# Blocks of the next dense unit issued in the last steps of four attentions (two-block transformer kernel, one core)

### What does this kernel compute?

```python
# first block: dilated attention and gated delta rule side by side, from one projection
proj = h @ w_in                       # (512 x 1024) @ (1024 x ...)
out_a = gated_deltanet(qa, ka, va, gate_a, beta_a, alpha_a, ...)
out_b = dilated_attention(qb, kb, vb, rel_bias)
x = x + rmsnorm(concat([out_a, out_b]) @ w_out)
x = x + rmsnorm((silu(h @ w_gate) * (h @ w_up)) @ w_down)
# second block, even layer: differential attention and neighbourhood attention from one h (768 tokens)
#   p = softmax(q1 k1) - lam * softmax(q2 k2);  out = p @ v
#   neighbourhood: softmax(q k * scale + bias) @ v over 8x16 windows and 256 context tokens
# then concat @ w_out_e, gated feed-forward
# second block, odd layer: grouped-query attention (8 heads, 2 key heads) and Hyena from one h
#   proj = h @ w_in_o; gqa_attend(...); Hyena uses columns of the same projection (w_hy)
# then concat @ w_out_o, gated feed-forward
```

### Which lines change?

In steps N to N+3 of each attention, TensorE also issues blocks of the dense unit that comes next: 2, 1, 1, 0 blocks of the gates after dil; 1, 1, 1, 0 of the first w_na_qk unit after diff (512 + 256 columns); 1, 1, 1, 0 of the first w_out_e unit after na (512 + 256 columns); 2, 2, 2, 0 of the first w_hy unit after gqa. The units begin later with the blocks that are left. Before the first such block TensorE waits until the scores of pair N-2 have been read, since the dense sums use their PSUM banks. For w_out_e, whose first two units go block by block together, the three blocks of the second unit are issued by themselves after the attention.

```diff
-def unit_products(k, pe, bank, u, hi, lo, blocks, widths, ready=None):
+def unit_products(k, pe, bank, u, hi, lo, blocks, widths, ready=None, at=(0, DT)):
     slot = u % SPLITS
-    for b in range(blocks):
+    for b in range(at[0], min(at[1], blocks)):
...
-    last.then_inc(k.unit_done, 1)
+    if at[1] >= blocks:
+        last.then_inc(k.unit_done, 1)
...
+    def place_free(self, pe):
+        biased = self.pairs[-2]["bias"] is not None
+        pe.wait_ge(self.maxed if biased else self.exps, 2 * self.nth(len(self.pairs) - 1))
...
-    def tensor(self, pe, begun=0):
+    def tensor(self, pe, begun=0, beside=None):
         N = len(self.pairs)
         for p in range(N + 4):
             first = 1 if self.pairs[0]["joined"] else 2
             if 3 <= p < N + 3:
                 self.turn(pe, p - 3, 0, first)
             if begun <= p < N:
                 self.score(pe, p)
+            if p >= N and beside is not None:
+                if p == N:
+                    self.place_free(pe)
+                beside(p - N)
             if p < 3:
                 wide_products(self.k, pe, self.fill[p])
             if 3 <= p < N + 3:
...
             self.turn(pe, p - 3, self.closing(p - 3))
             if begun <= p < N:
                 self.score(pe, p)
+            if p >= N and beside is not None:
+                if p == N:
+                    self.place_free(pe)
+                beside(p - N)
...
+GATES_BESIDE = (2, 1, 1, 0)
+
+def gates_beside(k, pe, first, end):
     slot = FIRST["w_gdn_gates"] % SPLITS
-    pe.wait_ge(k.lo_done, FIRST["w_gdn_gates"] + 1)
-    pe.wait_ge(k.sem("norm_lo"), 2 * DT)
-    for b in range(DT):
+    if first == 0:
+        pe.wait_ge(k.lo_done, FIRST["w_gdn_gates"] + 1)
+        pe.wait_ge(k.sem("norm_lo"), 2 * DT)
+    for b in range(first, end):
...
-    last.then_inc(k.unit_done, 1)
+    if end == DT:
+        last.then_inc(k.unit_done, 1)
...
+NA_BESIDE, HY_BESIDE, MIX_E_BESIDE = (1, 1, 1, 0), (2, 2, 2, 0), (1, 1, 1, 0)
+
+def unit_beside(k, pe, name, lo, at, widths):
+    if at[0] == 0:
+        pe.wait_ge(k.lo_done, FIRST[name] + 1)
+    if at[1] > at[0]:
+        unit_products(k, pe, 0, FIRST[name], k.h_hi, lo, DT, widths, at=at)
...
-    k.pairs["dil"].tensor(pe)
+    k.pairs["dil"].tensor(pe, beside=lambda n: gates_beside(k, pe, *spans(GATES_BESIDE)[n]))
...
-    k.pairs["diff"].tensor(pe)
-    na_project(k).tensor(pe, k.lo2, stored=k.pairs["diff"].all_stored())
-    k.pairs["na"].tensor(pe)
+    k.pairs["diff"].tensor(pe, beside=lambda n: unit_beside(k, pe, "w_na_qk", k.lo2, spans(NA_BESIDE)[n], (S, CTX)))
+    na_project(k).tensor(pe, k.lo2, stored=k.pairs["diff"].all_stored(), done=sum(NA_BESIDE))
+    mix_e = lambda at, units: first_units(k, pe, "w_out_e", k.h_hi, k.mix_lo, (S, CTX), mix_lower("mix_e"), slice(*at),
+                                          MIX_E_ORDER, units=units)
+    k.pairs["na"].tensor(pe, beside=lambda n: mix_e(spans(MIX_E_BESIDE)[n], (0,)))
     pe.wait_ge(*k.pairs["na"].stored_to(23))
-    first_units(k, pe, "w_out_e", k.h_hi, k.mix_lo, (S, CTX), mix_lower("mix_e"), order=MIX_E_ORDER)
+    mix_e((0, sum(MIX_E_BESIDE)), (1,))
+    mix_e((sum(MIX_E_BESIDE), DT), (0, 1))
...
-    k.pairs["gqa"].tensor(pe, 1)
+    k.pairs["gqa"].tensor(pe, 1, lambda n: unit_beside(k, pe, "w_hy", k.lo2, spans(HY_BESIDE)[n], (S,)))
     dense_tensor(k, pe, "w_hy", 12, k.h_hi, k.lo2, (S,), k.sem("hy_taps_done"), behind=lambda j: hy_project_tensor(k, pe, j),
-                 stored=k.pairs["gqa"].all_stored())
+                 stored=k.pairs["gqa"].all_stored(), done=sum(HY_BESIDE))
```

More of the change, by code:

```diff
@@ L1 @@
 import collections
+import itertools
 import concourse.bass as bass
@@ L291, in unit_products, with first_units @@
             col += n
-    last.then_inc(k.unit_done, 1)
-def first_units(k, pe, name, hi, lo, widths, ready, at=slice(0, DT), order=range(DT), banks=(0, 2)):
+    if at[1] >= blocks:
+        last.then_inc(k.unit_done, 1)
+def first_units(k, pe, name, hi, lo, widths, ready, at=slice(0, DT), order=range(DT), banks=(0, 2), units=range(SPLITS)):
     u0 = FIRST[name]
@@ L301, in first_units @@
         pe.wait_ge(ready[0], ready[1] + n + 1)
-        for i in range(SPLITS):
+        for i in units:
             slot = (u0 + i) % SPLITS
@@ L313, in first_units, with dense_tensor @@
                 last.then_inc(k.unit_done, 1)
-def dense_tensor(k, pe, name, tiles, hi, lo, widths, evac, ready=None, nbuf=4, behind=None, banks=(0, 2, 4, 6), stored=None):
+def dense_tensor(k, pe, name, tiles, hi, lo, widths, evac, ready=None, nbuf=4, behind=None, banks=(0, 2, 4, 6), stored=None, done=0):
     v0 = FIRST[name]
@@ L331, in dense_tensor @@
             pe.wait_ge(k.lo_done, v0 + j + 1)
-        unit_products(k, pe, banks[j % nbuf], v0 + j, hi, lo, DT, widths, ready if j == 0 else None)
+        unit_products(k, pe, banks[j % nbuf], v0 + j, hi, lo, DT, widths, ready if j == 0 else None, (done if j == 0 else 0, DT))
         if behind is not None:
@@ L654, in __init__, with tensor @@
         self.slots = slots
-    def tensor(self, pe, lo, ready=None, stored=None):
+    def tensor(self, pe, lo, ready=None, stored=None, done=0):
         k, n = self.k, self.tiles
@@ L672, in tensor @@
                         pe.wait_ge(k.lo_done, u + 1)
-                    unit_products(k, pe, 2 * (i % 3), u, k.h_hi, lo, DT, widths)
+                    unit_products(k, pe, 2 * (i % 3), u, k.h_hi, lo, DT, widths, at=(done if i == 0 else 0, DT))
             elif i < n + self.units:
@@ L2173, in dil_project_scalar @@
     split_ahead(k, s, FIRST["w_dil_v"] + 4 + SPLITS)
-def gdn_project_tensor(k, pe):
+GATES_BESIDE = (2, 1, 1, 0)
+def gates_beside(k, pe, first, end):
     slot = FIRST["w_gdn_gates"] % SPLITS
-    pe.wait_ge(k.lo_done, FIRST["w_gdn_gates"] + 1)
-    pe.wait_ge(k.sem("norm_lo"), 2 * DT)
-    for b in range(DT):
+    if first == 0:
+        pe.wait_ge(k.lo_done, FIRST["w_gdn_gates"] + 1)
+        pe.wait_ge(k.sem("norm_lo"), 2 * DT)
+    for b in range(first, end):
         w = slice(b * GATES, (b + 1) * GATES)
@@ L2184, in gdn_project_tensor @@
                         (k.h_hi[:, b, 0:S], k.lo1[:, b, 0:S]), b == 0, b == DT - 1)
-    last.then_inc(k.unit_done, 1)
+    if end == DT:
+        last.then_inc(k.unit_done, 1)
+def gdn_project_tensor(k, pe):
+    gates_beside(k, pe, sum(GATES_BESIDE), DT)
     def behind(j):
@@ L3160, in load_hyena, with spans @@
         sp.dma_start(b[name], d[src]).then_inc(k.sem(landed), 16)
+NA_BESIDE, HY_BESIDE, MIX_E_BESIDE = (1, 1, 1, 0), (2, 2, 2, 0), (1, 1, 1, 0)
+def spans(counts):
+    ends = list(itertools.accumulate(counts))
+    return list(zip([0] + ends[:-1], ends))
+def unit_beside(k, pe, name, lo, at, widths):
[3 more added lines that the diff above has]
+        unit_products(k, pe, 0, FIRST[name], k.h_hi, lo, DT, widths, at=at)
 def tensor_program(k, pe):
```

### Where does the old version spend its time?

One profiled execution on the slowest core, in us unless ns is written; L12 is line 12 of the kernel. 1 busy time (PEld: TensorE's weight loads), 2 busy tenths in 40 slices (PEclk: granted clock), 3 DMA queues, 4 the chain that ended last, 5 costly groups with the idle time before them and its releaser, 6 DMA issues.

```text
span 2489.3 us, 37832 instructions
## 1 busy us (share of the span) xinstructions
PE 2428.1 (98%) x14711; PEld 1984.4 (80%) x14711; DVE 1511.5 (61%) x2120; ACT 974.4 (39%) x1541; POOL 829.9 (33%) x446
## 2 busy tenths in 40 slices
PE   8999999999999999998999999999999999999999
PEld 6778877888886877776888888888887757788887
DVE  6765756458567975696366866644777487424242
ACT  4566643232225554357242122122256332423232
POOL 2533033544441221233223323232224322354443
PEclk9999999999999999999999999999999999999999
DMA  6222023445431101130123433322321111233222
GB/s 247 85 68 77 3 68 127 144 144 178 143 131 39 51 26 33 55 75 2 60 93 111 160 125 129 118 94 95 125 68 50 52 68 51 85 110 102 93 101 85
DMA packets 78682, 228.53 MB, mean 92 GB/s; under 512 B 21568, under 2 KB 23616, under 8 KB 77898
## 3 DMA queue, kind: packets, MB, share of 16 engines
q1 hardware_dynamic: 65176, 177.12, 21.6%
q10 hardware_dynamic: 13362, 49.40, 5.9%
HBM read 224.37 MB, written 2.12 MB: 91 GB/s over the span
## 4 chain that ended last, share of the span: by engine, by line
PE 85%; DVE 7%; issue 4%; ACT 3%; POOL 2%; DMA 0%; SPq 0%; DVEq 0%; POOLq 0%; ACTq 0%
PE ps L273 23%; PE ps L274 23%; PE ps L275 22%; PE ps L1098 2%; PE ps L1061 2%; POOL w_lo L3099 1%; PE ps L1079 1%; PE ps L854 1%; DVE rstd L753 1%; PE ps L356 1%; PE ps L354 1%; PE ps L355 1%; PE ps L871 1%; PE ps L466 1%; PE ps L2871 1%
## 5 line engine op out<-in xcount | busy, mean ns | idle before, releaser
L3099 POOL TENSOR_TENSOR w_lo<-ring,w_hi 128x1024 fp32r<-128x1024 f32 x288 | 703.9, 2444 | 1170.0 <-ACT w_hi L266 667.4
L273 PE MATMUL ps<-act_hi,w_hi 128*128 128x512 f32 x2280 | 842.5, 370 | 4.7 <-DVE act_lo_mixer L587 2.4
L275 PE MATMUL ps<-act_hi,w_lo 128*128 128x512 f32 x2280 | 828.4, 363 | 0.0
L274 PE MATMUL ps<-act_lo_ffn,w_hi 128*128 128x512 f32 (+1 forms) x1408 | 513.0, 364 | 0.0
L273 PEld LDWEIGHTS ps<-act_hi,w_hi 128*128 128x128 f32 x2280 | 429.1, 188 | 93.3 <-issue 16.4
L275 PEld LDWEIGHTS ps<-act_hi,w_lo 128*128 128x128 f32 x2280 | 428.2, 188 | 71.9
L266 ACT CAST w_hi<-ring 128x1024 fp32r<-128x1024 f32 (+1 forms) x167 | 172.6, 1034 | 662.3 <-PE ps L275 613.2
L1456 ACT CAST w_hi<-ring 128x1024 fp32r<-128x1024 f32 (+1 forms) x132 | 137.6, 1043 | 457.3 <-PE ps L275 457.3
L1348 DVE SCALAR_TENSOR_TENSOR ada_place<-ada_place 128x1024 f32<-128x1024 f32 x180 | 284.8, 1582 | 25.2 <-DMA ada_place<-in_w_ada 10.3
L274 PEld LDWEIGHTS ps<-act_lo_ffn,w_hi 128*128 128x128 f32 x1408 | 265.1, 188 | 41.0
L273 PE MATMUL ps<-hidden_hi,w_hi 128*128 128x512 f32 x704 | 256.6, 364 | 1.8 <-DVE hidden_lo L1539 1.5
(11 more groups left out here) (446 smaller groups left out, 3313.8 us busy)
## 6 DMA issues: line engine op xcount, KB each, us to landing
ring<-in_w_ffn SPq DMA_DIRECT2D x204, 512.0 KB, 3.3
ada_place<-in_w_ada ACTq DMA_DIRECT2D x90, 512.0 KB, 4.2
ring<-in_w_gdn SPq DMA_DIRECT2D x16, 512.0 KB, 3.2
ring<-in_w_hy SPq DMA_DIRECT2D x12, 512.0 KB, 3.3
ring<-in_w_dil_qk SPq DMA_DIRECT2D x8, 512.0 KB, 8.8
ring<-in_w_out SPq DMA_DIRECT2D x8, 512.0 KB, 3.3
ring<-in_w_diff_qk SPq DMA_DIRECT2D x8, 512.0 KB, 3.2
ring<-in_w_na_qk SPq DMA_DIRECT2D x8, 512.0 KB, 3.3
```

What stands on the lines that cost most here:

```text
L273: pe.matmul(out, w[0], x[0], start=start, stop=False)
L274: pe.matmul(out, w[0], x[1], start=False, stop=False)
L275: return pe.matmul(out, w[1], x[0], start=False, stop=stop)
L3099: pool.tensor_tensor(k.w_lo[:, a % SPLITS, :], k.ring[:, a % SLOTS, :], k.w_hi[:, a % SPLITS, :].bitcast(F32), ALU.subtract).then_inc(k.lo ...
```

### How long did it take before?

| | |
|---|---|
| time, median of 3 runs | 2491.18 us (2490.26 to 2491.74) |
| the profiled execution | 2491.1 us, span of its instructions 2489.3 us |
| TensorE busy | 2428.1 us, 98% of the span |
| TensorE weight loads | 1984.4 us (80%, under the matmuls) |
| VectorE, ScalarE, GpSimd busy | 61%, 39%, 33% |
| granted TensorE clock | 0.997 of full speed over the span |
| chain that ended last | TensorE 85%, VectorE 7%, issue 4%, ScalarE 3%, GpSimd 2% |

### What happened to the run time?

About level: a run takes 0.43% less time than it did.

The changed kernel took 2480.18 us (median of 6 runs, 2478.19 to 2483.62) against 2490.70 us (median of 6, 2488.24 to 2491.74) before: a ratio of 0.9957, with a 95% interval of 0.9947 to 0.9967. That is 10.5 us faster. The forecast was 2484.0 us, with a range of 2482.4 to 2487.6 us: the direction was right, and the gain was larger than the range allowed. The profiled execution took 2480.38 us, with a span of 2478.6 us.

The account below looks back on a forecast made before the run. TensorE, busy 98% of the span, was taken to bound the kernel. Filling its holes was to gain 3.2 (gqa) + 2.6 (na) + 0.5 (diff) + 0.9 (dil) = 7.2 us, giving 2484.0 us, range 2482.4 to 2487.6.

Parts of the forecast that it names:

- The bound: Whole kernel: TensorE, busy 98% of the span, sets the time; in the four tails it idles 8.58 us awaiting other engines.
- Grouped-query attention, forecast 3.2 us: Last steps of gqa: two blocks (1.36 us) fill each of three holes of about 1.1 us, gaining 3.2 us.
- neighbourhood attention, 2.6 us: Last steps of na: one block of 1.05 us meets each hole of about 0.95 us, gaining 2.6 us.
- Differential and dilated attention, forecast 0.5 and 0.9 us: Last steps of diff and dil: smaller holes, partly elsewhere than the blocks; changes cost perhaps 0.1 us each; gains 0.5 and 0.9.
- The blocks delay copies, and the holes come back: Attention tails: delayed transposes and sums lose 0.7 us in each of twelve steps, giving 2491.5 us; within 0.2% 0.17, slower 0.03.

### Why was the forecast right in direction and too small in size?

The change made the kernel 10.5 us faster (2490.70 to 2480.18 us). The main cause is that dense blocks now run while TensorE used to wait, in the last steps of the four attentions (their tails). The traces give 9.0 us for it: 1.8 us each in the dilated and the differential attention, 2.5 us in the neighbourhood attention and 3.0 us in the grouped-query attention. When the same blocks were done there, thrown away and done again in their old place, 13.2 us of extra matmuls cost 4.2 us; the other 9.0 us fitted into time that TensorE had not used before.

- **The bound.** The forecast said that TensorE sets the time and stands still in these steps only for copies and scaled probabilities of the other engines. That held: after the change the records list no idle time of TensorE in any of the four stretches, and the gain was carried to the end, since the traces keep their distance through all dense stages behind, except where the granted clock differs.
- **Grouped-query attention, forecast 3.2 us; neighbourhood attention, 2.6 us.** The holes were three in each, of about 1.1 and 0.95 us, and a block or two stood in each. Measured: 3.0 and 2.5 us. With the blocks in these two tails alone the kernel took 2484.97 us, 5.2 us less than the kernel before, and the trace showed 5.5 us in the tails. These terms were right within 0.2 us each; both gains stayed below the idle time that was listed there (3.40 and 2.84 us).
- **Differential and dilated attention, forecast 0.5 and 0.9 us. This is the step that failed.** The forecast took the idle time of the records (0.87 and 1.47 us) as the most that could be had, and took off 0.37 and 0.57 us for changes between transposes and dense blocks and for blocks that stand beside the holes. Measured: 1.8 us in each, also when these two tails alone had blocks (2487.08 us, 3.1 us less than before, 3.5 us in the trace). The two terms together were 2.1 us too small, for two reasons. First, the bound was wrong: 1.2 us more than the idle time was gained, 0.9 us of it in the differential attention. In one step there 0.26 us was listed as idle, but the next matmul could start 0.50 us earlier, because the last matmul's recorded length ran on over time that a following matmul overlaps. Second, the 0.9 us that was taken off was not lost. In that same step 0.49 us of the free 0.50 us was gained; the assumed 0.1 us for a change shows in the grouped-query attention, where the two changes of a step cost 0.22 us. Blocks beside a hole cost little either: in the dilated attention two of them stood ahead of a wait for GpSimd that was listed at 0.80 us, and 0.9 us was gained there, since that wait ran on meanwhile.
- **The length of a lone matmul.** The Trainium skill, on the page "TensorE: Matmul & The Clock Gate", section "Single matmul latency", puts the drain of a lone bf16 matmul at about 175 ns. The trace agrees in kind: behind the 128-column transposes of the differential attention (f32) 0.50 us was free where 0.26 us was listed, 0.24 us more. Behind the 64-column transposes of the grouped-query attention it was only 0.06 us more.
- **The blocks delay copies, and the holes come back (the strongest way to a loss).** This did not happen. With all of a tail's blocks in its first step, though, the last two holes of the grouped-query tail stayed at 1.15 and 1.10 us and the four tails gained 3.7 instead of 9.0 us. A hole was filled only by work that stood in it.
- **What lies beyond the tails, about 1.5 us.** The forecast had no term for it. In the first pair of traces 1.8 us of the difference comes from stretches that the change doesn't touch, in which TensorE was granted 1.2 GHz for a few microseconds in one kernel and 2.4 GHz in the other: near 750 and 2057 us before, near 252 us after. A repeat of the changed kernel gave 2480.06 us, 10.5 us again. Over 11 runs of the changed kernel the granted clock averaged 0.9977, against 0.9973 over 53 of the kernel before, worth 1.0 us. But 9.0 us lies inside the intervals of both measurements (8.2 to 13.2 and 7.2 to 13.9 us), so this part is likely and not shown. The kernel with 2.93 us of matmuls added behind the last of the four tails, meant to bring the fall near 2057 us back, took 2483.39 us, with no fall there in its trace. Whether the change makes such falls rarer, and how, stays open.
- **The range.** The forecast was 3.8 us too high: 1.8 us for the tails (9.0 us against 7.2 us), 1.5 us beyond them, and 0.5 us because it started from 2491.2 us, where the six runs of the kernel before have their median at 2490.7 us. With the tails alone at 9.0 us it would have been 2482.2 us, 0.2 us below the range: the two undersized terms were just enough to leave the range, and the rest carried the time further out.

### What carries over to other kernels?

At the end of a software pipeline the hand-overs between engines leave a hole in every step, and independent work fills it, if it is placed step by step and in pieces about as long as the hole; the same amount in one place fills one hole. When such holes are costed on TensorE, the distance between the starts of the matmuls on either side should be taken and what the matmuls cost back to back subtracted; the idle time that the profile lists left out 0.24 us of a hole behind 128-column transposes here and 0.06 us of one behind 64-column transposes. The changes to other work and back then take their price from it, 0.22 us a step in the grouped-query attention. To price the filling before rearranging results, issue the same work with its result unused and see how much of it shows in the time.

### What did the runs show of the hardware?

Matmuls of two kinds alternate at little cost. In the grouped-query tail the two changes of a step cost 0.22 us. In the differential tail a dense block began 0.14 us behind the start of two transposes, its first two matmuls stood 0.32 us apart instead of 0.23 us, and the next sum began 0.11 us behind the block's last matmul.

The granted clock falls in few places (near 26, 153, 252, 750, 1250, 1815 and 2057 us in the eight traces of seven kernels), near 1815 us in all eight, near 252 us in all but that of the kernel before, near 750 us in that one alone, and near the others in some; one fall costs about 0.7 to 1.9 us. What TensorE did ahead of them differs: in the kernel before it did 16 matmuls of one column in 1.96 us ahead of the fall near 26 us, and paused for 2.36 us ahead of that near 2057 us. Near 2057 us it was there in the four traces in which the grouped-query tail gained 1.1 us or less, and missing in the four in which it gained 3.0 us, with the matmuls added behind it as well. The runs of one kernel differ by 5 us, about half of the gain that was to be measured, and are the longer the lower their granted clock. The Trainium skill, on the page "TensorE: Matmul & The Clock Gate", section "What's actually happening", says of the number of matmuls that run at the lower clock when a kernel starts that "it's run-variable". The trace agrees in kind: the fall near 26 us, the earliest, is in four of eight traces.
